# First half of the second up unit moved ahead of the transposes of x's right columns, its weight split moved with it

### What does this kernel compute?

```python
def rms_norm(x, w):
    x32 = x.astype(jnp.float32)
    y = x32 * lax.rsqrt(jnp.mean(x32 * x32, axis=-1, keepdims=True) + NORM_EPS)
    return (y * w.astype(jnp.float32)).astype(x.dtype)
...
for l in range(DEPTH):
    ...                                   # three gated branches give mixed
    x = x + mixed @ w_o[l]
    h = rms_norm(x, norm2_w[l])
    x = x + jnp.square(jax.nn.relu(h @ w_up[l])) @ w_down[l]
return x
```

### What was edited?

In TensorE's list the first half of unit `up1` moves from behind `V4` to `V7` to ahead of them. In VectorE's list the split of its weights, `+up1`, moves from behind `wr13` to between `V2` and `V3`. ScalarE's list stays. Both layers use the same lists.

```diff
-PE_LATE = """wo0 wo1 wo2 wo3 wo4 wo5 wo6 wo7 wo8 wo9 wo10 wo11 wo12 V0 V1 V2 V3 wo13 up0.0 V4 V5 V6 V7 up1.0 up2.0 up3.0 up0.1
+PE_LATE = """wo0 wo1 wo2 wo3 wo4 wo5 wo6 wo7 wo8 wo9 wo10 wo11 wo12 V0 V1 V2 V3 wo13 up0.0 up1.0 V4 V5 V6 V7 up2.0 up3.0 up0.1
...
-+wo13 +up0 V0 V1 wr12 V2 V3 wr13 +up1 +up2 V4 +up3 V5 V6 V7 +up4 RM hl0 +up5 +up6 +up7 df0 su0 dl0 su1 hl1 +dn0 hl2
++wo13 +up0 V0 V1 wr12 V2 +up1 V3 wr13 +up2 V4 +up3 V5 V6 V7 +up4 RM hl0 +up5 +up6 +up7 df0 su0 dl0 su1 hl1 +dn0 hl2
```

### What did one profiled run look like?

The page is one execution under the profiler, slowest core; times in us unless marked ns, Lnnn a source line. Parts: engine busy times, 40 slices in busy tenths (PEclk is TensorE's granted clock), DMA queues, the critical chain, the costliest instruction groups (busy, mean ns, idle before and its releaser), DMA issues.

```text
span 1581.6 us, 21319 instructions
## 1 busy us (share of the span) xinstructions
PE 1560.7 (99%) x7480; PEld 1277.0 (81%) x7480; DVE 1040.7 (66%) x1487; ACT 772.2 (49%) x1163; POOL 106.9 (7%) x92
## 2 busy tenths in 40 slices
PE   8999999999999999999999999999999999999998
PEld 7877778888878888888787777788887888888886
DVE  5577774554776757585866777655457676665778
ACT  5557552322556364546445566432235563636362
POOL 0000000000121011110100000000002111101010
PEclk9999999999999999999999999999999999999999
DMA  7321224532585655747322212155316855656553
GB/s 229 109 81 54 82 79 147 168 112 80 126 198 156 171 148 141 180 107 206 64 81 98 90 54 80 54 169 177 107 53 152 234 120 173 146 170 138 140 126 94
DMA packets 132298, 201.48 MB, mean 127 GB/s; under 512 B 6592, under 2 KB 82912, under 8 KB 132192
## 3 DMA queue, kind: packets, MB, share of 16 engines
q1 hardware_dynamic: 107536, 153.36, 29.1%
q0 software_dynamic: 23936, 46.14, 17.5%
q10 hardware_dynamic: 720, 0.61, 0.1%
HBM read 170.74 MB, written 2.10 MB: 109 GB/s over the span
## 4 chain that ended last, share of the span: by engine, by line
PE 88%; DVE 8%; DVEq 1%; ACT 1%; issue 1%; DMA 0%; ACTq 0%
PE acc L584 19%; PE acc L585 19%; PE acc L586 19%; PE acc L647 6%; PE acc L649 6%; PE acc L648 6%; DVE wl_rows L1179 3%; PE acc L606 3%; PE acc L608 2%; PE acc L607 2%; DVE x_tokens L1539 1%; PE bank L784 1%; PE bank L803 1%; PE bank L795 1%; DVE ul L1198 1%
## 5 line engine op out<-in xcount | busy, mean ns | idle before, releaser
L584 PE MATMUL acc<-uh,wh 128*128 128x512 f32 x1152 | 453.6, 394 | 4.2 <-DVEq L1273 3.8
L585 PE MATMUL acc<-ul,wh 128*128 128x512 f32 x1152 | 449.6, 390 | 0.0
L586 PE MATMUL acc<-uh,wl 128*128 128x512 f32 x1152 | 449.6, 390 | 0.0
L584 PEld LDWEIGHTS acc<-uh,wh 128*128 128x128 f32 x1152 | 216.9, 188 | 55.8 <-issue 6.0
L586 PEld LDWEIGHTS acc<-uh,wl 128*128 128x128 f32 x1152 | 216.9, 188 | 45.9
L585 PEld LDWEIGHTS acc<-ul,wh 128*128 128x128 f32 x1152 | 217.1, 188 | 43.9
L1179 DVE TENSOR_TENSOR wl<-raw,wh 128x1024 fp32r<-128x1024 f32 x142 | 174.0, 1225 | 104.4 <-ACT wh L879 91.8
L879 ACT ACTIVATE wh<-raw 128x1024 fp32r<-128x1024 f32 x142 | 150.6, 1060 | 140.5 <-PE acc L586 88.8
L879 ACT ACTIVATE wh_rows<-raw_down 128x1024 fp32r<-128x1024 f32 x140 | 148.5, 1061 | 131.7 <-PE acc L649 103.2
L1179 DVE TENSOR_TENSOR wl_rows<-raw_down,wh_rows 128x1024 fp32r<-128x1024 f32 x140 | 171.5, 1225 | 27.9 <-ACT wh_rows L879 15.3
L1043 ACT ACTIVATE gate_tanh<-gate_tanh 128x512 f32<-128x512 f32 x40 | 25.3, 633 | 164.4 <-DVEq L1210 164.4
(11 more groups left out here) (261 smaller groups left out, 2443.9 us busy)
## 6 DMA issues: line engine op xcount, KB each, us to landing
raw<-in_w_in_dram SPq DMA_DIRECT2D x39, 1024.0 KB, 5.2
raw<-in_w_up_dram SPq DMA_DIRECT2D x32, 1024.0 KB, 6.3
raw_down<-in_w_down_dram SPq DMA_DIRECT2D x32, 1024.0 KB, 9.0
raw_down<-raw_down POOLq DMA_DIRECT2D x44, 512.0 KB, 5.7
raw_down<-in_w_down_dram POOLq DMA_DIRECT2D x32, 512.0 KB, 6.2
raw_branch<-in_w_in_dram SPq DMA_DIRECT2D x12, 1024.0 KB, 5.0
raw_branch<-in_w_branch_dram SPq DMA_DIRECT2D x12, 1024.0 KB, 5.0
raw_down<-in_w_o_dram SPq DMA_DIRECT2D x8, 1024.0 KB, 8.3
```

Of the source, the lines that this page charges most:

```text
L584: nc.tensor.matmul(a[:], wh[slot][:, k, :], right_h, start=at_k == 0, stop=False)
L585: nc.tensor.matmul(a[:], wh[slot][:, k, :], right_l, start=False, stop=False)
L586: last = nc.tensor.matmul(a[:], wl[slot][:, k, :], right_h, start=False, stop=at_k == n - 1)
```

### How long did it take before?

| what | value |
|---|---|
| time, median of 3 | 1579.87 us (1579.54 to 1581.86) |
| the profiled execution: its span | 1581.6 us |
| TensorE (PE) busy | 1560.7 us, 99% of the span |
| VectorE (DVE) busy | 1040.7 us, 66% |
| ScalarE (ACT) busy | 772.2 us, 49% |
| PE waits at the transposes (L664) for `wr13`'s drain (L1595) | 1.3 us in all, 2 times |

### Faster or slower?

Slower: a run takes 0.65% more time than it did.

The changed kernel takes 1591.91 us (median of 4 runs, 1590.30 to 1592.64), the kernel before 1580.86 us (4 runs, 1579.54 to 1583.44): ratio 1.0065, 95% interval 1.0054 to 1.0077. It is 11 us slower, where 7.2 us were forecast on top of 1579.87 us.

A forecast was written before the change was run, and what follows sets the result against it. The prediction took TensorE to bound the kernel, following a short chain through VectorE and ScalarE. A delay of 3.6 us in each of two layers, 7.2 us on top of 1579.87 us, gave 1587.1 us, range 1584.6 to 1588.9.

The forecast's parts named there:

- up1.0 cannot start before `wr13` ends: Ahead of up1.0 on TensorE: up1.0 accumulates in bank 1, which wr13 frees, so it starts at 467.62 us.
- the second wait of about 2 us from ScalarE's order: At up2.0 on TensorE: ScalarE splits up2's weights only after V4, so TensorE waits about 2 us.
- 1.4 us a layer for that case: In both layers: if only the second wait failed to appear, 2 x 1.4 us slower, 1582.7 us.
- nothing further on takes the delay up: Behind up2.0 in both layers: TensorE has no wait that could take up the delay, so the sum is 7.2 us.
- its twelve matmuls take 2.83 us: up1.0 on TensorE: twelve matmuls take 2.83 us, so V4 starts at 470.45 in place of 466.22, 4.23 us later.
- 3.6 us a layer: At up2.0 in each layer: it starts near 474.4 us against 470.75 before, 3.6 us later.
- the delay of `wr13`: On VectorE: +up1 ahead of wr13 puts its end off by 1.40 us, from 466.03 to 467.43.

### Why was the prediction wrong?

Forecast were 1587.1 us, 7.2 us more than before, with a range up to 1588.9 us; measured were 1591.9 us, 11 us more. The direction was right, and so was the chain of waits but for one stall that it left out; the duration of one piece was not. Of the 4.8 us missed, 3.2 are that duration and 1 is the base; the last 0.6 us wasn't located, and the four runs of the changed kernel spread over 2.3 us.

**Main cause.** TensorE cannot work ahead at the place where `up1.0` (the first half of the second up unit) was put. `up1.0` needs accumulator bank 1, which VectorE frees only at the end of the same step (`wr13`) that the transposes `V4` to `V7` waited for, so the old wait of 0.63 us was not filled; the split of its weights, moved ahead of `V3` and `wr13` on VectorE, put both off and made TensorE wait 1.09 us inside `up0.0` and 0.57 us ahead of `up1.0`; and with `V4` behind `up1.0`, ScalarE, which has `V4` ahead of `up2`'s weight split in its list, made those weights late and TensorE idled another 1.92 us at `up2.0`. On top, TensorE's clock fell to half behind the waits and stretched `up1.0` from 2.83 to 4.42 us. From the transposes of `V0` to `up2.0` a layer took 17.96 us in place of 12.93, twice 5.03 us, 10.1 of the 11 us. Of the 5.03 us, 2.95 are idle time (1.09 + 0.57 + 1.92 less the old 0.63) and 1.59 the slow clock over `up1.0`. The last 0.5 lies at the three waits as well (0.18, 0.11 and 0.21 us): running matmuls overlap (each is 0.39 us long and they start 0.23 us apart), and at a wait that overlap is lost. The new order on TensorE alone, with VectorE's list left as it was, gave all of the 5.03 us (stretches of 17.97 and 17.95 us): there `up1.0` waited 1.88 us for the low part of its own weights.

**Right: up1.0 cannot start before `wr13` ends.** It started 465.66 - 455.95 = 9.71 us behind `V0`, forecast were 467.62 - 457.82 = 9.80. With `up1` in another bank the wait of 0.57 us ahead of it was gone and it started 0.6 us before `wr13` ended.

**Right: the second wait of about 2 us from ScalarE's order.** It was 1.92 us; with the split of `up2`'s weights moved ahead of `V4` it went away and the kernel took 1586.10 us (ratio 1.0030 to the kernel before, against 1.0065). The way from `V0` to `up2.0` was then 14.21 us, 1.28 us over the 12.93; the prediction had given 1.4 us a layer for that case.

**Right: nothing further on takes the delay up.** From `V0` of the first layer to the end of the span the kernel took 1590.2 - 455.95 = 1134.3 us, before 1581.6 - 457.82 = 1123.8 us: 10.5 us more, no less than the two stretches.

**Wrong: "its twelve matmuls take 2.83 us".** This term of the sum, the duration of `up1.0`, was mis-sized: it took 4.42 us, 1.59 us more in each layer, 3.2 us in all. The duration was taken from a row at the full clock, and the sum kept that clock although it put new idle time right in front. The test was made on the kernel in which TensorE's list alone was changed, where the waits ahead of `up1.0` and `up2.0` were 1.88 and 1.92 us. With both filled by matmuls that nothing uses, the clock stayed full in the profiled run, `up1.0` took 2.87 us and the way from `V0` to `up2.0` 16.39 us, which is 3.46 us over the 12.93 us of before, where 3.6 us a layer were forecast. The kernel took 1588.50 us (at most 1588.95) against 1593.20 us (at least 1591.85) without the added work. Forecast 7.2 us plus 3.2 us for the clock is 10.4 us, against 11 measured.

The trace before had the warning. In it TensorE waits 2.32 us at another place, at 437 us, and the windows there show the clock fall right behind. Columns: stretch, us, busy time of PE, PEld, DVE, ACT and POOL, the granted clock, the DMA share and GB/s.

```profile
434.00:436.00 2.00, 0.84 (x4) 0.38 (x2) 1.74 (x3) 1.57 (x3) 0.00 (x0) 1.00 1.13 194
436.00:438.00 2.00, 0.84 (x2) 0.77 (x3) 1.91 (x2) 1.84 (x3) 1.20 (x1) 0.74 0.26 43
438.00:440.00 2.00, 2.00 (x6) 1.52 (x6) 1.81 (x3) 0.48 (x1) 1.06 (x2) 0.50 1.12 194
```

It was a warning and no certainty. The changed kernel has the same wait, of 2.33 us, and in its trace the clock stayed full behind it:

```profile
438.00:440.00 2.00, 2.00 (x10) 1.65 (x9) 1.81 (x2) 0.22 (x2) 1.44 (x2) 1.00 1.13 193
```

Of the eight kernels profiled, all with this wait (2.31 to 2.33 us), the clock fell behind it in five.

The Trainium skill, "TensorE: Matmul & The Clock Gate", section "A second HAM failure mode: psum-queue depth-cycling", tells of another kernel where TensorE idles briefly between groups of matmuls and the clock keeps switching between its two levels. The trace of the changed kernel agrees: behind waits of 1.09 and 0.57 us `up1.0` ran at 0.50. But such waits did not always do it, as said under "Open".

**Left out: the stall at up0.0's fourth tile.** Moving the split of `up1`'s weights ahead of `V3` makes `up0.0` wait 1.09 us for `V3`'s low part; the prediction named only the delay of `wr13`. In the full change it is hidden, as `up1.0` had to wait for `wr13` anyhow. With VectorE's list alone changed it showed: TensorE waited 1.09 and then 0.67 us, the clock fell behind that, the way from `V0` to `up2.0` was 15.96 us, and the kernel took 1586.46 us.

**The base.** The forecast stood on 1579.87 us from three runs; more runs gave 1580.86 us (4) and 1581.61 us (17). About 1 us of the miss is that.

**Open.** With the split of `up2`'s weights moved ahead, waits of 1.13 and 0.56 us stood ahead of `up1.0` as in the change, and in the profiled run the clock stayed full in both layers. Why it fell in the change and not there was not found, and no more why it fell behind the wait at 437 us in some traces only. In the profiled run in which the waits were filled it did not fall, but there it stayed full behind the unfilled wait at 437 us too. So what bears out that idle time brings the fall at `up1.0` is the gap between the timed runs with and without the added work (2.9 us at the least, four runs each), not that one trace.

### What carries over to other kernels?

Before a piece of work is moved into a wait, list all that it needs itself, its weights and also its output bank, and look which instruction releases each: if it is the one that ended the wait, or comes behind it, nothing is filled. Then go through the lists of the other engines for what now stands behind the moved work; here a split on ScalarE did, and cost three times the wait that was to be filled. And price every new TensorE wait with the matmuls behind it at the lower clock, as one case beside the one at the full clock.

### What was not expected of the hardware?

- In the profiled run of the change TensorE's clock fell from 2.4 to 1.2 GHz behind waits that sum to 1.66 us (1.09 and 0.57), over most of the `up1.0` that followed, at a price of 1.6 us in each layer (4.42 us in place of 2.83).
- The same waits did not always do it. A wait of 2.3 us at 437 us, alike in all eight kernels, was followed by a fall in five traces and by none in three. And in profiled runs the clock was down around `up1.0` in both layers of the change and of either half alone, in neither layer with `up2`'s split moved ahead, and with the banks traded only in one layer and only behind the last wait. Runs of one kernel spread over 1 to 5 us; where they spread most, the mean granted clock varied with them (0.995 to 0.998).
- Work that nothing uses can pay: sixteen added matmuls a layer, in TensorE's waits, took 4.7 us off the median of the kernel with TensorE's half of the change; the stretches from `V0` to `up2.0` account for 3.2 us of it (17.97 to 16.39 and 17.95 to 16.38). It was still 6.9 us slower than the kernel before.
